# Two mixers, experts and a second block on one core: the norm root moved behind the convolution products, one more second buffer for expert weights, and an output projection of 512 columns

## The diff under test

Three parts are made together.

1. Convolution. The root is no longer applied to the tokens before they are multiplied. VectorE scales each chunk by the norm's gain as it lands, and the first product starts from these; the squares of the second half are made later and their sum stands behind the first unit's passes on TensorE. The root is applied to the results: its square to one factor (read straight from PSUM by VectorE, where ScalarE copied it), the root itself to the filtered product. The filler is 4 calls (8 passes) of 256 columns where it was 12 (24 passes).
2. Experts. `TWICE` is 6 where it was 7: unit 6 of the odd quads has a second buffer too. It lies in the constants, from `reset` on (`reset`, the masks `lev`, `cosm`, `sinm`, `rotm` and part of `cosn`). That 1 MB is loaded with the expert unit before the layer and with the constants again after it; the sum of the masks is made in the second block.
3. Output projection. For each chunk, upper times upper and lower times upper stay apart: one pass of 512 columns with the upper weights writes upper and lower data side by side, one pass of 256 columns has the lower weights. VectorE adds the halves of the bank; ScalarE squares the sum from SBUF, where it read PSUM twice.

```diff
--- before.py
+++ after.py
@@ -38,7 +38,7 @@
 SLOT = 32
 ROUNDS = -(-T // SLOT)
 QU = 12
-TWICE = 7
+TWICE = 6
 MLA_SCALE = 192.0 ** -0.5
 NSA_SCALE = 128.0 ** -0.5
 MASKED = -1e30
@@ -289,17 +289,22 @@
 
         second_slots = arena[:, 0:4 * UNIT].rearrange("p (s n) -> p s n", n=UNIT)
 
+        borrowed = CONST_AT["reset"][0]
+        assert borrowed + UNIT <= CONST_AT["sinn"][0]
+
         def expert_slot(u, odd=False):
 
+            if odd and u == TWICE:
+                return consts[:, borrowed:borrowed + UNIT]
             if odd and u >= TWICE:
-                return x2_flat[:, 0:UNIT] if u == 10 else second_slots[:, 3 if u == 11 else u - TWICE, :]
+                return x2_flat[:, 0:UNIT] if u == 10 else second_slots[:, 3 if u == 11 else u - TWICE - 1, :]
             if u < RING:
                 return ring[:, u, :]
             return more_slots[:, u - RING, :] if u < QU - 1 else at_flat[:, :]
 
         a = Place()
         cv_yt, cv_yh, cv_n, cv_nh = a(DC, T), a(DC, T), a(DC, T), a(DC, T)
-        cv_csb, cv_z, cv_t = a(2, T), a(T + 2), a(T)
+        cv_csb, cv_z, cv_t, root_2 = a(2, T), a(T + 2), a(T), a(T)
         whole_small = a(SMALL_N)
         assert a.at <= more
         a = Place(0, arena_parts)
@@ -364,6 +369,14 @@
 
         a = Place(b_at_0, arena_parts)
         n_parts, p_parts, v_parts = a(DC, SEQ), a(48, SEQ), a(12, SEQ)
+        every_part = Place(b_at_0, arena_parts)(DC + 48 + 12, SEQ)
+
+        def lower_and_upper(at, apart):
+
+            return [every_part[:, at + k:at + k + apart + 1:apart, :] for k in range(DC)]
+
+        b_ohs_wide = lower_and_upper(DC + F_Q, F_HZ - F_Q)
+        b_ons_wide = lower_and_upper(DC + F_NZ, 48 - F_NZ)
         b_ns = [p_parts[:, F_F:F_F + DC, :], n_parts]
         b_ohs = [p_parts[:, F_Q:F_Q + HEADS, :], p_parts[:, F_HZ:F_HZ + HEADS, :]]
         b_ons = [v_parts[:, 0:HEADS, :], p_parts[:, F_NZ:F_NZ + HEADS, :]]
@@ -420,11 +433,21 @@
                         sp.wait_ge(*use)
                     sp.dma_start(expert_slot(u), experts[layer, 0, u]).then_inc(moe_sem[layer][f"landed{u}"], 16)
 
+            def load_borrowed(layer):
+
+                sp.wait_ge(moe_sem[layer][f"landed{TWICE}"], 16)
+                sp.dma_start(expert_slot(TWICE, True), experts[layer, 1, TWICE]).then_inc(moe_sem[layer][f"landed{TWICE}"], 16)
+
+            def give_back(use):
+
+                sp.wait_ge(*use)
+                sp.dma_start(expert_slot(TWICE, True), consts_in[:, borrowed:borrowed + UNIT]).then_inc(const_in, 16)
+
             def load_experts(layer):
                 m = moe_sem[layer]
                 experts_first(layer, [u for slot in (1, 2, 0) for u in (slot, PAIRS_OF_SLOTS + slot)])
                 sp.wait_ge(pr_done, 8 * layer + 8)
-                for u in range(TWICE, QU):
+                for u in range(TWICE + 1, QU):
                     if u == 10:
                         sp.wait_ge(route["lg_done"], layer + 1)
                     if u == 11:
@@ -467,27 +490,36 @@
                         free[u] = use
                     else:
                         free_more[u - RING] = use
+                return m["used"], last * (2 * QU) + (3 * QU + TWICE + 1)
 
             load_dense(*[(cv_pe, 2 * u + 2) for u in range(PAIRS_OF_SLOTS)])
-            sp.dma_start(consts[:, first_c:], consts_in[:, first_c:CONST_N]).then_inc(late_in, 16)
+            for at, end in ((first_c, borrowed), (borrowed + UNIT, CONST_N)):
+                sp.dma_start(consts[:, at:end], consts_in[:, at:end]).then_inc(late_in, 16)
             sp.dma_start(whole_small, consts_in[:, CONST_N:]).then_inc(late_in, 16)
             sp.dma_start(vecs[:, first_v:], vecs_in[:, first_v:]).then_inc(late_in, 16)
             for u in range(PAIRS_OF_SLOTS, 12):
                 load_dense((cv_pe, 2 * u + 2))
                 if u < PAIRS_OF_SLOTS + QU - RING:
                     experts_first(0, [RING + u - PAIRS_OF_SLOTS])
+            load_borrowed(0)
             load_dense(*[(pr_done, 2 * u + 2) for u in range(4)])
-            load_experts(0)
+            back = load_experts(0)
             load_dense(*[(ml["a_done"], u + 1) for u in range(3)])
+            give_back(back)
             experts_first(1, range(RING, QU))
             load_dense(*[(ml["pj_done"], n) for n in (8, 14, 18, 23, 26)])
-            load_dense(*[(pr_done, 8 + 2 * u + 2) for u in range(4)])
-            load_experts(1)
+            load_dense((pr_done, 10))
+            sp.wait_ge(ml["q_ready"], 2)
+            load_borrowed(1)
+            load_dense(*[(pr_done, 8 + 2 * u + 2) for u in range(1, 4)])
+            back = load_experts(1)
             for layer in range(2):
                 for what, n in MAKES:
                     made = (b2["pj_done"], LAYER_TILES * layer + MADE[what, n])
                     if what in ("unit", "c1"):
                         load_dense(made)
+                    if layer == 0 and (what, n) == FIRST[PAIRS_OF_SLOTS - 1]:
+                        give_back(back)
                 load_dense(*[(b2["wo_done"], 16 * layer + 2 * u + 2) for u in range(8)])
             for c in range(0, DC, 2):
                 sp.wait_ge(b2["x_new"], 2 * DC + c + 2)
@@ -509,6 +541,21 @@
                 pe.matmul(o, lhsT[0], rhs[1], start=False, stop=False)
                 return pe.matmul(o, lhsT[1], rhs[0], start=False, stop=(k == n - 1))
 
+            def mm_wide(b, w, upper, pair, k, n):
+
+                o = psum[:, b, :].rearrange("p (a t) -> p a t", a=2)
+
+                def lower_pass():
+
+                    pe.matmul(psum[:, b, 0:SEQ], w[1], upper, start=False, stop=False)
+
+                if k:
+                    lower_pass()
+                m = pe.matmul(o, w[0], pair, start=(k == 0), stop=(k == n - 1))
+                if k == 0:
+                    lower_pass()
+                return m
+
             def whole_unit(a, b):
 
                 nonlocal n_unit
@@ -535,12 +582,13 @@
 
             every = slice(None)
 
-            def norm_sum(sq, n, w, bank):
-
-                for c in range(n):
+            def norm_sum(sq, n, w, bank, chunks=None):
+
+                for c in chunks or range(n):
                     t.next(nrm_sq)
                     m = mm(psum[:, bank, 0:w], C("ones"), sq[:, c, :], c, n)
-                m.then_inc(nrm_sum, 1)
+                    if c == n - 1:
+                        m.then_inc(nrm_sum, 1)
 
             def keep_clock(bank, n, wide_=512):
 
@@ -596,7 +644,7 @@
             def residual(layer, src, begin):
 
                 if layer == 0:
-                    t.next(late_in, 48)
+                    t.next(late_in, 64)
                     t.next(small_set, 4)
                     begin(0, range(7))
                     begin(1, range(7))
@@ -622,8 +670,8 @@
 
             def conv():
                 t.next(const_in, 32)
-                norm_sum(squares, DC, T, 7)
-                keep_clock(6, 12, 256)
+                norm_sum(squares, DC, T, 7, range(DC // 2))
+                keep_clock(6, 4, 256)
                 ready = split(DC)
                 for j in range(4):
                     for part in range(3):
@@ -636,9 +684,12 @@
                                     m = mm3(psum[:, half, 0:T], both(w, k, slice(half * P, half * P + P)), both(cv_ns, k, every), k, 8)
                                     if k == 7:
                                         m.then_inc(cv_pe, 1)
+                            norm_sum(squares, DC, T, 7, range(DC // 2, DC))
                             continue
                         for half in range(2):
                             n = 6 * j + 2 * part + half
+                            if n == 7:
+                                t.next(nrm_root)
                             if n >= 8:
                                 pe.wait_ge(cv_y, 2 * ((n - 8) // 6) + half + 1)
                             for k in range(8):
@@ -756,6 +807,7 @@
                         m = mm3(psum[:, 4 + c, 0:T], both(w, k, slice(c * P, c * P + P)), both(ml_qs, k, every), k, 8)
                 m.then_inc(ml["a_done"], 1)
                 t.next(ml["a_copied"])
+                t.next(const_in, 16)
                 mm(psum[:, 6, 0:T], C("rotm"), ml_kr, 0, 1).then_inc(ml["krot_done"], 1)
                 n_out = 0
 
@@ -1050,8 +1102,8 @@
                         rest(half, k)
                         if source and u == half == 0:
                             t.next(b2["on_lo"])
-                        m = mm3(psum[:, b, 0:SEQ], both(w, k, slice(half * P, half * P + P)),
-                                both((b_ohs, b_ons)[source], k, every), 8 * source + k, 16)
+                        m = mm_wide(b, both(w, k, slice(half * P, half * P + P)), (b_ohs, b_ons)[source][0][:, k, :],
+                                    (b_ohs_wide, b_ons_wide)[source][k], 8 * source + k, 16)
                         if k == 7:
                             m.then_inc(b2["wo_done"], 1)
 
@@ -1176,26 +1228,26 @@
```

(77 more changed lines are left out.)

## What the kernel has to compute

```python
def short_conv_mixer(hn, w_in, conv_w, w_out):      # hn = rmsnorm(h, g), 272 tokens x 1024
    bcu = hn @ w_in                                 # 1024 x 3072
    b, c, u = jnp.split(bcu, 3, axis=-1)
    z = c * u
    z = lax.conv_general_dilated(z, conv_w, window_strides=(1,), padding=((CONV_W - 1, 0),), ...)
    return (b * z) @ w_out

def expert_block(args):                             # each of 64 experts: 1024 x 256, 1024 x 256, 256 x 1024
    xb, e = args
    hh = jax.nn.silu(xb @ w_gate[e]) * (xb @ w_up[e])
    return hh @ w_down[e]

# second block, each of two layers, 256 tokens
y = jnp.concatenate([o_h, o_n], axis=-1) @ w_out[layer]       # 2048 x 1024
x = x + rmsnorm_2(y, post_norm[layer])
```

## Where the time went without the edit

| | |
|---|---|
| time, median of 3 runs | 1835.77 us (1835.57 to 1837.12) |
| time of the profiled execution | 1834.1 us |
| its span | 1832.3 us |
| PE busy | 1665.3 us, 91% |
| DVE busy | 831.7 us, 45% |
| ACT busy | 648.6 us, 35% |
| read from HBM | 524.10 MB, 287 GB/s over the span |

### One profiled run, no edit

The page is one execution under the profiler, slowest core; times in us unless marked ns, Lnnn a source line. Parts: engine busy times, 40 slices in busy tenths (PEclk is TensorE's granted clock), DMA queues, the critical chain, the costliest instruction groups (busy, mean ns, idle before and its releaser), DMA issues.

```text
span 1832.3 us, 30962 instructions
## 1 busy us (share of the span) xinstructions
PE 1665.3 (91%) x12314; PEld 1199.3 (65%) x12314; DVE 831.7 (45%) x1503; ACT 648.6 (35%) x1169; POOL 62.9 (3%) x58
## 2 busy tenths in 40 slices
PE   8999788887879999978887878899999999999997
PEld 8995333342425869534242424499998989999897
DVE  5652121221214754322121212279866656886663
ACT  4432111111112643211111101166557645655763
POOL 1100000000001000000000000000001110000110
PEclk9999898888889999998888989999999999999999
DMA  8769999999999414999999999935542343554232
GB/s 311 241 263 414 422 422 421 421 422 422 421 421 418 163 64 158 415 422 422 421 421 421 422 421 421 409 116 169 177 162 93 99 155 126 173 170 155 93 116 92
DMA packets 89228, 526.48 MB, mean 287 GB/s; under 512 B 10032, under 2 KB 10288, under 8 KB 39728
## 3 DMA queue, kind: packets, MB, share of 16 engines
q1 hardware_dynamic: 89136, 525.19, 72.9%
HBM read 524.10 MB, written 1.05 MB: 287 GB/s over the span
## 4 chain that ended last, share of the span: by engine, by line
PE 59%; DMA 24%; SPq 8%; DVE 7%; ACT 2%; issue 1%; DVEq 0%
DMA arena<-experts 15%; PE banks L504 13%; PE banks L508 11%; PE banks L510 10%; PE banks L509 10%; DMA ring<-experts 9%; SPq L443 7%; PE banks L704 5%; PE banks L685 3%; PE banks L723 3%; DVE arena L1617 1%; DVE hT L1742 1%; DMA ring<-dense 1%; PE banks L565 1%; ACT arena L1456 1%
## 5 line engine op out<-in xcount | busy, mean ns | idle before, releaser
L508 PE MATMUL banks<-arena_parts,ring_parts 128*128 128x256 f32 (+1 forms) x1444 | 417.3, 289 | 7.3 <-ACT arena L1162 3.1
L510 PE MATMUL banks<-arena_parts,ring_parts 128*128 128x256 f32 (+1 forms) x1444 | 409.0, 283 | 0.0
L509 PE MATMUL banks<-arena_parts,ring_parts 128*128 128x256 f32 (+1 forms) x1444 | 408.4, 283 | 0.0
L504 PEld LDWEIGHTS banks<-arena 128*128 128x128 f32 (+1 forms) x2416 | 292.0, 191 | 56.1 <-issue 43.5
L704 PE MATMUL banks<-ring,arena 128*32 128x512 f32 x1536 | 232.5, 709 | 105.8 <-DMA ring<-experts 105.5
L504 PE MATMUL banks<-arena 128*128 128x128 f32 (+3 forms) x2416 | 325.2, 289 | 1.9 <-ACT arena L1162 1.4
L1162 ACT ACTIVATE arena<-banks 128x256 f32<-128x256 f32 (+9 forms) x366 | 156.7, 454 | 391.3 <-PE banks L716 153.3
L1597 DVE TENSOR_TENSOR ring_parts<-ring,ring_parts 128x1024 fp32r<-128x1024 f32 x204 | 245.2, 1236 | 100.1 <-ACT ring_parts L1162 88.3
L508 PEld LDWEIGHTS banks<-arena_parts,ring_parts 128*128 128x128 f32 x1444 | 272.5, 189 | 15.6 <-issue 7.9
L1162 ACT ACTIVATE ring_parts<-ring 128x1024 fp32r<-128x1024 f32 x208 | 215.8, 1057 | 176.5 <-DMA ring<-dense 176.0
L509 PEld LDWEIGHTS banks<-arena_parts,ring_parts 128*128 128x128 f32 x1444 | 272.8, 189 | 0.3
(11 more groups left out here) (223 smaller groups left out, 1570.3 us busy)
## 6 DMA issues: line engine op xcount, KB each, us to landing
ring<-experts SPq DMA_DIRECT2D x192, 1024.0 KB, 26.5
arena<-experts SPq DMA_DIRECT2D x160, 1024.0 KB, 22.1
ring<-dense SPq DMA_DIRECT2D x224, 512.0 KB, 4.8
at<-experts SPq DMA_DIRECT2D x16, 1024.0 KB, 24.0
x<-experts SPq DMA_DIRECT2D x16, 1024.0 KB, 22.5
consts<-consts_in SPq DMA_DIRECT2D x1, 1414.0 KB, 12.5
vecs<-vecs_in SPq DMA_DIRECT2D x1, 1125.5 KB, 14.5
hT<-h_in SPq DMA_DIRECT2D x2, 544.0 KB, 4.7
```

Of the source, the lines that this page charges most:

```text
L504: return pe.matmul(o, lhsT, rhs, start=(k == 0), stop=(k == n - 1))
L508: pe.matmul(o, lhsT[0], rhs[0], start=(k == 0), stop=False)
L509: pe.matmul(o, lhsT[0], rhs[1], start=False, stop=False)
L510: return pe.matmul(o, lhsT[1], rhs[0], start=False, stop=(k == n - 1))
```

## Measured

The kernel needs nearly the same time, 0.2% less.

| | before | changed |
|---|---|---|
| median of 22 runs each | 1836.11 us (1833.25 to 1839.12) | 1832.49 us (1830.15 to 1837.29) |
| span of the profiled execution | 1832.3 us | 1828.6 us |
| PE busy | 1665.3 us | 1662.2 us |
| read from HBM | 524.10 MB | 525.15 MB |

The ratio is 0.998 (95% interval 0.9974 to 0.9986). The kernel became faster by 3.6 us, less than half of the 7.8 us forecast, and the median lies 0.5 us above the range.

What follows compares the result with a forecast made beforehand. Three stages had their own bounds: TensorE waiting for a chain at the start, transfers in the expert loops, TensorE's passes in the projection. 1835.8 - 3.0 - 5.0 + 0.5 - 0.3 = 1828.0 us, range 1823.5 to 1832.0.

Steps and rivals of the forecast that it cites:

- the second buffer: Expert loops, bound by transfers: one more unit (1.05 MB) loaded ahead takes 2.5 us off each layer, -5.0 us.
- The start: Convolution's start: TensorE's first real pass near 11.3 us instead of 16.84, 5.5 us earlier; net -3.0 us.
- so it arrives: Convolution: TensorE is full to 125 us, so the start's net 3.0 us gain reaches the end.
- 1.8 for the sums: Convolution's start: sums now standing in TensorE's full queue give back about 1.8 us.
- 1 for slow passes: Convolution's start: early passes may run like the fillers, 0.22 us each instead of 0.11, giving back perhaps 1 us.
- The loading of the constants again in MLA: MLA: loading the constants again falls where transfers have room; +0.5 us allowed.
- The 0.3 us for the masks' sum leaving the routing: Routing: the masks' sum no longer made there, -0.3 us.
- The projection: Output projection: 128 of 384 passes fewer gain 0.5 us a layer; VectorE's sum at the last tile returns it: 0.
- The rival way that the forecast named: Convolution keeps TensorE waiting; constants' transfers delay MLA's and second block's units beyond the loops' gain: 1840 us; slower 0.05.

## Review

### Why the forecast of 1828.0 us was wrong

The kernel took 1832.49 us against 1836.11 before, a gain of 3.6 us where 7.8 were forecast from 1835.8. Step by step:

**The main cause: the second buffer was priced by its bytes alone.** With the lending of the constants' room alone undone the kernel took 1834.13 us, so the second buffer, forecast at 5.0 us, was worth 1.6 (1.1 by the ratios). The step said: the expert loops are bound by transfers, one unit of 1 MB less behind the start of the loop is 2.5 us a layer, 5.0 together. In the traces the loops became shorter by 1.00 and 1.12 us. The transfers did give what was forecast: from the loop's first transfer to the last landing that holds TensorE, 409.35 us became 407.20 and 409.81 became 407.15, 4.8 us in all. But a stage bound by transfers also has TensorE's passes ahead of the first freed buffer and behind that last landing. Gate and up units are used in the order 0 to 7, and the single-buffered ones are those that land last; when unit 6 got a second buffer, the last to land became unit 5, with the passes of three units behind it instead of two. They took 4.83 and 3.50 us instead of 3.68 and 1.97: 2.7 us of the 4.8 were given back, 1.7 of them for the third unit's passes at full clock (three units took 2.78 us where the granted clock was 1.00, two took 1.92) and 1.0 because the granted clock behind these landings was lower (0.57 and 0.80 instead of 0.51 and 1.00).

The nine traces of this study agree. From the loop's first transfer to the last landing it takes 409.24 to 410.27 us with seven single units and 406.92 to 407.89 with six, 2.4 us less in the mean. What stands behind those gate and up passes takes 18.8 us in 16 of the 18 loops and up to 0.9 more in the two where the clock was lower. In the mean of the traces with the order of use unchanged (two without the second buffer, three with it) the two loops gained 3.6 us together, where this pair has 2.1. That the place of the passes is the cause was shown by moving them: with units 6 and 7 used first in all quads but the first and the last (and the first two written out ahead of the loop), the kernel took 1828.94 us, ratio to the kernel before 0.9958 (0.9946 to 0.997) where the changed kernel has 0.998 (0.9974 to 0.9986), and 1.7 us stood behind the landing of layer 1. With the same turn from the first quad on it took 1831.26 us: the passes then stand ahead of the loop's first transfer, which went out 37.9 us after the residual stage's first instead of 35.36.

The price by bytes also left out what the lent unit's own transfer does when it goes out, at 69.4 us between dense units of the convolution. TensorE's wait near 87 us is 0.67 to 1.98 us in the four traces with that transfer there and 0.49 to 0.50 us in the four where nothing is lent or the unit is loaded later; the kernel before has no such wait. From the fifth dense unit to the first expert transfer of the residual stage it takes 76.55 to 78.99 us in the first four and 75.99 to 76.56 in the others, 1.8 us less in the mean. An estimate from these traces, 3.6 less 1.8, comes near the 1.6 us that lending was worth. As a time it is not shown: with the unit loaded later the kernel took 1831.96 us, 0.5 less than the changed one and within the intervals.

**The start: its gain was right, "so it arrives" was not.** The step had the first product at 11.3 us, 5.5 earlier, and 3.0 us net, though its own terms, 5.5 less 1.8 for the sums less 1 for slow passes, give 2.7. It started at 11.38 us, and when two units were done 3.70 us were gained, so the 1.8 us for the sums was right. The allowance of 1 us for passes at half rate was not needed: the first real passes came every 0.12 to 0.13 us, though the filler before them came every 0.24 us. What failed is the sentence that TensorE is full to 125 us and so keeps what it gains. TensorE's 50.00 of 50.00 us from 75 to 125 us was read; the margin of the engine that feeds it was not. VectorE got two multiplications more for each of eight chunks:

```profile
82.00:86.00 4.00, 4.00 (x33) 3.81 (x31) 3.66 (x8) 1.79 (x3) 1.98 (x2) 1.00 0.59 206
86.00:90.00 4.00, 3.33 (x27) 3.30 (x27) 3.72 (x9) 0.93 (x3) 0.78 (x1) 1.00 0.66 206
```

These are the changed kernel's stretches (us, PE, PEld, DVE, ACT, POOL, PEclk, DMA share, GB/s). The kernel before, which is some 3.3 us behind at this point, has PE at 4.00:

```profile
86.00:90.00 4.00, 4.00 (x34) 4.00 (x33) 2.73 (x7) 2.38 (x3) 0.45 (x1) 1.00 0.46 165
89.30:93.30 4.00, 4.00 (x34) 4.00 (x33) 3.65 (x6) 1.20 (x3) 1.31 (x2) 1.00 0.66 204
```

VectorE has 2.73 us of work in the same stretch and 3.65 in the one 3.3 us later, so its busy time alone doesn't tell the kernels apart; TensorE's wait for its result does. At 86.7 us TensorE waits 0.67 us for VectorE's result of a chunk, and by the residual stage 1.33 of the 3.70 us are gone (another part of them at 55.7 us, where a step of TensorE took 0.40 us instead of 0.125). Taking one of the two multiplications out gave 1830.97 us with a ratio interval (0.9952 to 0.9979) that overlaps the changed kernel's, and in its trace the wait was 1.98 us, behind a late dense unit. So a wait for VectorE's result is seen in every kernel with the changed convolution and not in the kernel before, but which of its new steps makes it stays open. The changed convolution without the lent unit's transfer in it (never lent, or loaded later) gave back 0.8 to 1.3 us in four traces, so most of the 1.33 is there without lending.

**The loading of the constants again in MLA** was allowed 0.5 us and cost nothing that the traces show: that stretch took 137.65 us before (571.62 to 709.27) and 137.32 after. The 0.3 us for the masks' sum leaving the routing didn't come either: 35.35 and 35.36 us from the residual stage's first expert transfer to the loop's first, since TensorE did not wait for it: in the kernel before the sum took VectorE 0.95 us from 136.39 us on, while TensorE was in 48 passes from 132.94 to 138.53. The forecast gave no reason for that term.

**The projection** was forecast at zero, and it was: in the last layer, from the ScalarE step just behind its dense stretch (1699.30 and 1695.60 us) to the last root it took 121.92 us before and 121.93 after. Both halves of the argument can be read in the changed kernel's last tile:

```profile
1815.17 0.39 PE L554 MATMUL banks<-arena_parts,ring_parts 128*128 128x512 f32 x1
1815.40 0.59 PE L536 MATMUL banks<-arena,consts 128*128 128x256 f32 x2
1815.60 0.69 DVE L2218 TENSOR_REDUCE arena<-banks 128x256 f32<-128x512 f32 x1 [2.96 <-PE banks L554]
1816.32 0.42 ACT L1201 ACTIVATE arena<-arena 128x256 f32<-128x256 f32 x1 [3.23 <-DVE arena L2218]
1816.79 0.70 PE L536 MATMUL banks<-arena,consts 128*128 128x256 f32 x2 [0.80 <-ACT arena L1201]
```

A chunk of the product takes 0.35 us where three passes took 0.36, about 1 us over the layer's 128 chunks (forecast: 0.5), and the sum of the halves stands in the way for 0.69 us at the end, with TensorE idle for 0.80.

The 1.1 us that the second block lost in this pair of traces are not explained by the change: at 1669.87 us, in the dense stretch of its last layer, TensorE comes out of a wait of 1.13 us for a dense unit that took 8.28 us to land, and in the nine traces of this study that block took between 656.5 and 661.2 us in no order that follows the edits.

The rival way that the forecast named, a convolution kept waiting and transfers of the constants that delay MLA's and the second block's units, with 1840 us, was right in its first half, not seen in its second, and far too large.

### What to carry to other kernels

In this kernel a loop bound by transfers took (work ahead of the first freed buffer) + (bytes from there) / rate + (work behind the last landing). Another buffer takes bytes out of the middle term and puts the work of its unit into one of the other two, unless the order of use changes with it: use the double-buffered units first where the transfers run, and last where the loop starts and ends. And before a gain at a full engine is passed on to the end, look at how full the engine is that feeds it, in the slices where it will now have more to do, and at which transfers stand behind the one that is put in.

### What the runs showed of the hardware

The transfers kept one rhythm whatever the kernel did: a 1 MB unit landed about every 2.5 us in the expert loops (for example at 1144.42 and 1146.90 us where units 6 and 7 were used first in all quads but the first and the last), 421 GB/s with a DMA share of 1.01.

I had not expected how short a wait costs clock. In the kernel that leaves one multiplication a chunk out of the convolution TensorE was idle for 1.98 us, its next passes came every 0.125 us, and then it ran at the lower of its two levels (1.2 GHz) for a while, with 0.23 us for a pass. These are its stretches of 2 us (same columns):

```profile
86.00:88.00 2.00, 0.55 (x5) 0.33 (x3) 1.89 (x4) 1.06 (x1) 0.29 (x1) 1.00 0.37 33
88.00:90.00 2.00, 1.47 (x11) 1.47 (x12) 1.86 (x4) 0.43 (x1) 0.77 (x1) 1.00 0.84 274
90.00:92.00 2.00, 2.00 (x11) 2.00 (x10) 1.90 (x4) 0.95 (x2) 0.45 (x1) 0.50 0.53 217
92.00:94.00 2.00, 2.00 (x13) 2.00 (x12) 1.98 (x2) 1.37 (x2) 0.90 (x1) 0.65 0.00 0
```

The granted clock is 0.50 and 0.65 in the last two, and 24 passes are made where some 34 fit. The wait of 1.87 us in the kernel that uses units 6 and 7 first from the first quad on had the same sequel (0.61 and 0.54 in the stretches 88 to 90 and 90 to 92 us); the changed kernel's wait of 0.67 us had none (clock 1.00 in its stretches above), nor had one of 1.36 us in the kernel with that order in all quads but the first and the last. The Trainium skill (TensorE: Matmul & The Clock Gate, section Why this matters for your kernels) advises against idle gaps above a certain length between bursts of matmuls, since the clock drops behind them. Here it dropped behind gaps shorter than those that the skill warns of, and the measurement decides.
